# Parked-tile buffers, inner normalisation and a new VectorE order in the last phase of a transformer-layer kernel

### Which function is being tuned?

```python
q = (xf @ w_pq).reshape(t, PEER_HEADS, 2, PEER_HALF)
s = jnp.einsum('thpd,hpkd->thpk', q, sub_keys)
sv, si = lax.top_k(s, PEER_TOPK)
comb = (sv[:, :, 0, :, None] + sv[:, :, 1, None, :]).reshape(t, PEER_HEADS, PEER_TOPK * PEER_TOPK)
gv, gp = lax.top_k(comb, PEER_TOPK)
...
idx = (i1 * PEER_KEYS + i2)
g = jax.nn.softmax(gv, axis=-1)
...
def block(args):
    x_blk, idx_blk, g_blk = args
    u = expert_u[idx_blk]
    a = g_blk * jax.nn.gelu(jnp.einsum('tkd,td->tk', u, x_blk), approximate=False)
    return jnp.einsum('tk,tkd->td', a, expert_v[idx_blk])
...
h = layer_norm(DN_ALPHA * h + ff, ln3_g[l], ln3_b[l])
```

### Which lines change?

- The index of a token tile is computed ahead of the softmax of its weights, for the first tile one step earlier still, the transposes of the index wait for the index alone, and the first gathers are due at step 9 of the first phase in place of step 12.
- In the v phase the dot products are spread over the first 60 expert tiles in place of 64, and the gathered values over tiles 4 to 63 and 68 to 111 in place of all 128.
- The loads get more buffers: four for activations and three for rows of expert_v, in place of two each. Finished token tiles 0 and 1 are parked in DRAM (`kept`), which frees two of the buffers; the first four expert tiles are loaded into buffers of their own.
- The residual of tiles 4 to 7 is loaded into `eo_acc` early and joined to the first addition of each tile.
- In each step VectorE multiplies one expert tile ahead, makes the low parts, and then adds the finished PSUM tile.
- The normalisation of tiles 2, 3, 0 and 1 is done within the last two groups; behind the last group only tiles 4 to 7 are normalised.

```diff
--- before.py
+++ after.py
@@ -1278,7 +1278,7 @@
 def tile_step(j):
     return unit_step(PH * j + PH - 1)
-FIRST_DOT = 12
+FIRST_DOT = 9
 DOTS_A, DOTS_G, DOTS_B = 352, 64, 96
 VALS_A, VALS_G, VALS_B = P, P, 2 * P
 WEIGH_A = 60
@@ -1297,6 +1297,20 @@
 def share(total, parts, n):
     return total * (n + 1) // parts - total * n // parts
+
+LAST_VALS, LN_TILES = 112, GROUPS - 2
+A_SLOTS, V_SLOTS = 4, 3
+
+def dots_b(e):
+    return share(DOTS_B, ETILES // 2 - 4, e) if e < ETILES // 2 - 4 else 0
+
+def vals_b(e):
+    half = ETILES // 2
+    if GE <= e < half:
+        return share(P // 4, half - GE, e - GE)
+    if half + GE <= e < LAST_VALS:
+        return share(P // 4, LAST_VALS - half - GE, e - half - GE)
+    return 0
 gathers = []
 nu = nv = 0
@@ -1316,11 +1330,11 @@
         gathers.append(("v", nv))
         nv += 1
 END_G = len(gathers)
-for n in range(GE * (GROUPS + 1)):
-    for _ in range(share(DOTS_B, ETILES // 2, n) if n < ETILES // 2 else 0):
+for e in range(ETILES + GE):
+    for _ in range(dots_b(e)):
         gathers.append(("u", nu))
         nu += 1
-    for _ in range(4 * share(VALS_B // 4, ETILES, n - GE) if n >= GE else 0):
+    for _ in range(4 * vals_b(e - GE)):
         gathers.append(("v", nv))
         nv += 1
 place = {g: n for n, g in enumerate(gathers)}
...
@@ -1650,12 +1666,19 @@
     keys = kf[:].rearrange("p h q k -> p (h q) k")
     return link(dve.tensor_tensor(pick[:], pick[:], keys.unsqueeze(2).broadcast_to([P, PH * 2, TOPK, TOPK]), ALU.mult))
-def route(j, n):
+def picked(j, n):
     if j >= 1:
         dve.wait_ge(rt_done, j)
     dve.wait_ge(chain, n)
     n = link(dve.tensor_reduce(rt[:, 1:3, :].rearrange("p q (h k) -> p h q k", h=PH),
                                pick[:].rearrange("p (h q) k c -> p h q k c", q=2), AX.X, ALU.add))
+    if j < GT:
+        dve.wait_ge(chain, n)
+        n = link(dve.scalar_tensor_tensor(idx_f[:], rt[:, 1, :], float(KEYS), rt[:, 2, :], ALU.mult, ALU.add))
+        dve.wait_ge(chain, n)
+        dve.tensor_copy(idx[:, j, :], idx_f[:]).then_inc(idx_done, 1)
+
+def route(j):
     dve.wait_ge(exp_done, j + 1)
     m = link(dve.tensor_reduce(gsum[:], gexp[:], AX.X, ALU.add))
     dve.wait_ge(chain, m)
@@ -1664,13 +1687,7 @@
     weight = gw[:, j, :] if j < GT else rt[:, 0, :]
     m = link(dve.tensor_tensor(weight.rearrange("p (h k) -> p h k", h=PH), gexp[:],
                                ginv[:].unsqueeze(2).broadcast_to([P, PH, TOPK]), ALU.mult))
-    if j < GT:
-        n = link(dve.scalar_tensor_tensor(idx_f[:], rt[:, 1, :], float(KEYS), rt[:, 2, :], ALU.mult, ALU.add))
-        dve.wait_ge(chain, n)
-        dve.tensor_copy(idx[:, j, :], idx_f[:]).then_inc(idx_done, 1)
-        dve.wait_ge(idx_done, j + 1)
-    else:
-        dve.wait_ge(chain, m)
+    dve.wait_ge(chain, m)
     dve.sem_inc(route_done, 1)
 def transposed_index(j):
...
@@ -1882,7 +1906,7 @@
 with ExitStack() as stage:
     sb, pb = local(stage)
-    ln = RowNorm("eo_ln", sb, gain, bias, rows=(spreads[:, 0, :], spreads[:, 1, :]))
+    ln = RowNorm("eo_ln", sb, gain, bias, rows=(ring[:, 2, :], ring[:, 3, :]))
     acc = sb("eo_acc", [P, DT, D])
     a_sb, v_sb, g_raw = sb("eo_a_raw", [P, 2, DN]), sb("eo_v_raw", [P, 2, D]), sb("eo_g_raw", [P, 2, NBLK, 2, GBLK])
     a_hi, a_lo = [w[:].rearrange("p (b x) t -> p b x t", b=2) for w in (late_hi, late_lo)]
@@ -1890,12 +1914,35 @@
 ps = [pb(f"eo_ps{i}", D) for i in range(2)]
 def a_raw(e):
-    return a_sb[:, e % 2, :]
+    if e < GE:
+        return v_sb[:, e // 2, e % 2 * DN:(e % 2 + 1) * DN]
+    i = e % A_SLOTS
+    return a_sb[:, i, :] if i < 2 else xg[:, 1, (i - 2) * DN:(i - 1) * DN]
 def v_raw(e):
-    return v_sb[:, e % 2, :]
-
-def whole_row(j):
+    if e < GE:
+        return acc[:, e, :]
+    i = (e - GE) % V_SLOTS
+    return xg[:, 0, :] if i == 0 else v_sb[:, i - 1, :]
+
+def a_loaded(eng, e):
+    if e < GE:
+        eng.wait_ge(first_in[e], 32)
+    else:
+        eng.wait_ge(a_in[e % A_SLOTS], 16 * ((e - GE) // A_SLOTS + 1))
+
+def v_loaded(eng, e):
+    if e < GE:
+        eng.wait_ge(first_in[e], 32)
+    else:
+        eng.wait_ge(v_in[(e - GE) % V_SLOTS], 16 * ((e - GE) // V_SLOTS + 1))
+
+NORM_ORDER = [2, 3, 0, 1, 4, 5, 6, 7]
+
+def whole_row(n):
+    j = NORM_ORDER[n]
+    if j < 2:
+        return ring[:, j, :]
     return xg[:, j, :] if j < GT else acc[:, j - GT, :]
 VAL_TILE = GROUPS // 2
@@ -1908,29 +1955,44 @@
         sp.wait_ge(prod, 2 * (r - 1))
     sp.dma_start(g_raw[:, r % 2, :, :, :], gate_d[:, :, 2 * r:2 * r + 2, :].rearrange("n p e t -> p n e t")).then_inc(g_in[r % 2], 16)
-load_gates(0)
-load_gates(1)
-for e in range(ETILES):
-    if e >= 2:
-        sp.wait_ge(a_lo_done, e - 1)
-    sp.dma_start(a_raw(e), act_d[e, :, :]).then_inc(a_in[e % 2], 16)
-    if e >= 2:
-        sp.wait_ge(v_lo_done, e - 1)
-    sp.dma_start(v_raw(e), v_rows[e, :, :]).then_inc(v_in[e % 2], 16)
-    if e % 2 == 0 and e >= 2 and e // 2 + 1 < ETILES // 2:
-        load_gates(e // 2 + 1)
-for t in range(DT):
-    if t < 2:
-        sp.wait_ge(v_lo_done, ETILES - 1 + t)
+for e in range(GE):
+    sp.dma_start(v_raw(e), v_rows[e, :, :]).then_inc(first_in[e], 16)
+    sp.dma_start(a_raw(e), act_d[e, :, :]).then_inc(first_in[e], 16)
+    if e % 2 == 0:
+        load_gates(e // 2)
+for j in range(2):
+    sp.wait_ge(sum_g, j + 1)
+    sp.dma_start(kept[j * P:(j + 1) * P, :], xg[:, j, :]).then_inc(kept_out[j], 16)
+for e in range(GE, ETILES):
+    if e >= GE + A_SLOTS:
+        sp.wait_ge(a_lo_done, e - A_SLOTS + 1)
+    elif e >= GE + 2:
+        sp.wait_ge(kept_out[1], 16)
+    sp.dma_start(a_raw(e), act_d[e, :, :]).then_inc(a_in[e % A_SLOTS], 16)
+    if e >= GE + V_SLOTS:
+        sp.wait_ge(v_lo_done, e - V_SLOTS + 1)
+    elif e > GE:
+        sp.wait_ge(a_lo_done, 2 * (e - GE))
     else:
-        sp.wait_ge(sum_done, t - 1)
-    sp.dma_start(v_raw(t), resid[(GT + t) * P:(GT + t + 1) * P, :]).then_inc(row_in[t], 16)
-    if t == 1:
+        sp.wait_ge(kept_out[0], 16)
+    sp.dma_start(v_raw(e), v_rows[e, :, :]).then_inc(v_in[(e - GE) % V_SLOTS], 16)
+    if e == GE:
+        load_gates(GE // 2)
+    elif e % 2 == 1 and (e + 1) // 2 < ETILES // 2:
+        load_gates((e + 1) // 2)
+    if e < 2 * GE:
+        t = e - GE
+        sp.wait_ge(v_lo_done, t + 1)
+        sp.dma_start(acc[:, t, :], resid[(GT + t) * P:(GT + t + 1) * P, :]).then_inc(row_in[t], 16)
+    if e == LN_TILES * GE:
         sp.wait_ge(val_done, GT * P // 4)
         ln.load(sp)
-for j in range(TT):
-    sp.wait_ge(ln.ln_done, j + 1)
-    sp.dma_start(dest[j * P:(j + 1) * P, :], whole_row(j)).then_inc(stored, 16)
+        for j in range(2):
+            sp.dma_start(ring[:, j, :], kept[j * P:(j + 1) * P, :]).then_inc(kept_in[j], 16)
+for n in range(TT):
+    j = NORM_ORDER[n]
+    sp.wait_ge(ln.ln_done, n + 1)
+    sp.dma_start(dest[j * P:(j + 1) * P, :], whole_row(n)).then_inc(stored, 16)
 sp.wait_ge(stored, 16 * TT)
@@ -1944,7 +2006,7 @@
 def _(act):
     def split(e):
         b, x = e // GE % 2, e % GE
-        act.wait_ge(v_in[e % 2], 16 * (e // 2 + 1))
+        v_loaded(act, e)
         act.activation(v_hi[:, b, x, :], v_raw(e), ACT.Copy).then_inc(v_hi_done, 1)
         act.wait_ge(prod, e + 1)
         act.activation(a_hi[:, b, x, :], a_raw(e), ACT.Copy).then_inc(a_hi_done, 1)
@@ -1956,16 +2018,21 @@
             hidden_gelu(act, 3)
         for x in range(GE):
             split(q * GE + x)
-    for j in range(TT):
+            if LN_TILES <= q < LN_TILES + GT // 2:
+                j = 2 * (q - LN_TILES) + x // 2
+                if x % 2 == 0:
+                    ln.square_root(act, j)
+                else:
+                    ln.normalise(act, j, whole_row(j))
+    for j in range(GT, TT):
         ln.square_root(act, j)
         ln.normalise(act, j, whole_row(j))
 @block.vector
 def _(dve):
     def multiply(e):
@@ -1981,44 +2048,50 @@
     def add(q, t):
         dve.wait_ge(out_mm[t % 2], 2 * q + t // 2 + 1)
         if q == 0:
-            dve.tensor_copy(acc[:, t, :], ps[t % 2][:]).then_inc(added[t % 2], 1)
+            dve.wait_ge(row_in[t], 16)
+            dve.scalar_tensor_tensor(acc[:, t, :], acc[:, t, :], ALPHA, ps[t % 2][:], ALU.mult, ALU.add).then_inc(added[t % 2], 1)
         else:
             dve.tensor_tensor(acc[:, t, :], acc[:, t, :], ps[t % 2][:], ALU.add).then_inc(added[t % 2], 1)
     done = DOTS_A + DOTS_G
     add_residual(dve, 1)
     spread_weights(dve, 2)
-    for q in range(GROUPS + 1):
+    multiply(0)
+    for q in range(GROUPS):
         if q == VAL_TILE:
             weigh(dve, 3)
         for x in range(GE):
-            if q < GROUPS:
-                multiply(q * GE + x)
+            if q * GE + x + 1 < ETILES:
+                multiply(q * GE + x + 1)
+            low_parts(q * GE + x)
             if q >= 1:
                 add(q - 1, x)
-            if q < GROUPS:
-                low_parts(q * GE + x)
-            if q < VAL_TILE:
-                for _ in range(share(DOTS_B, ETILES // 2, q * GE + x)):
```

(69 more changed lines are left out.)

### What does the profiler show before the change?

How to read it: one execution, slowest core, us unless ns; L and a number is a source line. 1 busy time by engine, 2 the same in 40 slices (tenths; PEclk the granted TensorE clock), 3 DMA queues, 4 the chain that set the end, 5 groups by cost and what they waited for, 6 DMA issues and landing times. The chain is left out here.

```text
span 3705.0 us, 42794 instructions
## 1 busy us (share of the span) xinstructions
PE 3103.8 (84%) x16184; PEld 2401.6 (65%) x16184; DVE 2125.5 (57%) x4487; ACT 1195.2 (32%) x1931; POOL 1444.6 (39%) x1116
## 2 busy tenths in 40 slices
PE   4995989688979899999999997666478778899994
PEld 3874777677768778887777765444256556566663
DVE  4134774215422358988777876666366566555555
ACT  3112551304121134343333334887221121222221
POOL 2101002500210025656767766776444444322222
PEclk9996799798989899999999998888699889999997
DMA  4333012422222368998999998999999999988883
GB/s 153 104 104 119 1 55 88 136 76 87 88 86 80 103 217 335 365 347 333 410 410 410 406 412 323 366 388 384 357 339 327 332 331 338 329 309 307 312 309 142
DMA packets 368045, 937.45 MB, mean 253 GB/s; under 512 B 31440, under 2 KB 130264, under 8 KB 366816
## 3 DMA queue, kind: packets, MB, share of 16 engines
q0 software_dynamic: 147456, 536.94, 38.2%
q1 hardware_dynamic: 220384, 397.77, 30.5%
HBM read 827.60 MB, written 106.98 MB: 252 GB/s over the span
## 5 line engine op out<-in xcount | busy, mean ns | idle before, releaser
L1406 POOL DMA_INDIRECT ex_ring<-in_expert_v,ex_idxT_sb x406 | 448.1, 1104 | 485.3 <-PE ex_ps_v L1431 363.5
L1406 POOL DMA_INDIRECT ex_ring<-in_expert_u,ex_idx_sb x322 | 410.8, 1276 | 427.3 <-DVE ex_hg L1415 239.5
L1415 DVE CUSTOM_DVE_ANT_0 ex_ring<-ex_ring,ex_xg 128x1024 f32<-128x1024 f32 x322 | 384.9, 1220 | 111.7 <-DMA ex_ring<-in_expert_u,ex_idx_sb 83.3
L106 PE MATMUL eo_ps<-eo_v_hi_sb,aT_late_hi 128*128 128x512 f32 x1024 | 409.6, 400 | 46.5 <-DVE aT_late_lo L1979 46.5
L1431 PE MATMUL ex_ps_v<-ex_ring,ex_w_sb 128*32 128x512 f32 x1624 | 267.2, 703 | 191.3 <-DMA ex_ring<-in_expert_v,ex_idxT_sb 147.6
L106 PE MATMUL ex_ps_h<-aT_late_hi,ex_uT_hi_sb 128*128 128x512 f32 x1024 | 414.4, 405 | 12.9 <-ACT ex_act L1559 8.0
L108 PE MATMUL ex_ps_h<-aT_late_hi,ex_uT_lo_sb 128*128 128x512 f32 x1024 | 403.1, 394 | 0.0
L107 PE MATMUL ex_ps_h<-aT_late_lo,ex_uT_hi_sb 128*128 128x512 f32 x1024 | 401.8, 392 | 0.0
L107 PE MATMUL eo_ps<-eo_v_lo_sb,aT_late_hi 128*128 128x512 f32 x1024 | 401.6, 392 | 0.0
L108 PE MATMUL eo_ps<-eo_v_hi_sb,aT_late_lo 128*128 128x512 f32 x1024 | 400.0, 391 | 0.0
L1986 DVE TENSOR_TENSOR eo_acc<-eo_acc,eo_ps 128x1024 f32<-128x1024 f32 x124 | 151.4, 1221 | 419.4 <-PE eo_ps L108 266.1
(11 more groups left out here) (328 smaller groups left out, 6613.6 us busy)
## 6 DMA issues: line engine op xcount, KB each, us to landing
ex_u_raw<-in_expert_u SPq DMA_DIRECT2D x128, 512.0 KB
eo_v_raw<-in_expert_v SPq DMA_DIRECT2D x128, 512.0 KB
act_d<-ex_act SPq DMA_DIRECT2D x128, 256.0 KB
gate_d<-ex_gate SPq DMA_DIRECT2D x8, 4096.0 KB
eo_g_raw<-gate_d SPq DMA_DIRECT2D x64, 512.0 KB
eo_a_raw<-act_d SPq DMA_DIRECT2D x128, 256.0 KB
h_d<-n_row SPq DMA_DIRECT2D x24, 512.0 KB, 2.6
pin_raw<-in_w_in SPq DMA_DIRECT2D x20, 512.0 KB
```

What stands on the lines that cost most here:

```text
L106: pe.matmul(ps, l_hi, r_hi, start=first, stop=False)
L1406: pool.indirect_dma_start(rows(n), None, table, bass.IndirectOffsetOnAxis(at, 0)).then_inc(ring_in[slot[n]], 16)
L1415: dve.tensor_tensor_reduce(out=u, in0=u, in1=xg[:, j, :], scale=1.0, scalar=0.0, op0=ALU.mult, op1=ALU.add, accum_out=hg[:, j, k:k + 1]).t ...
```

### How long did it take before?

| | before |
|---|---|
| median of 3 runs | 3696.43 us (3690.63 to 3697.85) |
| profiled execution, its own time | 3706.79 us |
| span of the profiled execution | 3705.0 us |
| TensorE (PE) busy | 3103.8 us (84%) |
| VectorE (DVE) busy | 2125.5 us (57%) |
| ScalarE (ACT) busy | 1195.2 us (32%) |
| GpSimd (POOL) busy | 1444.6 us (39%) |
| HBM read and written | 827.60 MB and 106.98 MB |

### What happened to the run time?

New time over old: 0.9826, so faster.

| | before | after |
|---|---|---|
| median | 3694.58 us (3690.63 to 3697.85) | 3629.87 us (3626.22 to 3634.42) |
| ratio | 1 | 0.9826, 95% interval 0.9809 to 0.9843 |
| span of the profiled execution | 3705.0 us | 3632.5 us |

The change saves 65 us, 1.7 per cent.

What follows compares the result with a forecast made beforehand. The prediction took DMA to bound the v phase's first half and TensorE its second, with little DMA left. Tail 28, start 6, steps 28 and index 6 gave 68 us off 3694.58: likeliest 3628 us, range 3598 to 3664.

Steps and rivals of the forecast that it cites:

- The order: VectorE's new order in the v phase mostly moves work into idle time ahead of its adds; gain nothing by itself.
- The steps: In the v phase, deeper buffers raise the DMA share from about 0.91 to 0.96; net gain 28 us.
- charge for the parked tiles: In the v phase, parked tiles add 2 MB each way, costing some 12 us.
- The other side: In the v phase, late expert rows delay the add and TensorE; 160 us lost against 68 gained, 3788 us; slower 0.05.
- The tail: Behind the last products, 50 us shrink to 22 through early residual joins and inner normalisation; gain 28 us.
- The earlier index: In the first phase, gathers three steps sooner fill empty DMA time; gain 6 us.
- The start: Ahead of the v phase's first product, 24 us become perhaps 18, as four expert tiles wait for no buffer; gain 6.

### Why the total came out right and its parts did not

**The main cause.** What made the kernel faster is the place of the add in VectorE's step, that is, of the instruction that adds a finished PSUM tile of TensorE into `eo_acc`. It now stands behind the low parts, the two subtractions that TensorE needs ahead of the products of an expert tile. With the add put behind the low parts and nothing else changed, the kernel before went from 3696.0 to 3634.8 us (ratio 0.9841, 0.9809 to 0.9872). The same exchange tells within the changed kernel: with each expert tile multiplied in its own step, it took 3616.5 us with the add behind the low parts and 3697.7 us with the add ahead of them, as slow as before. The whole change ends at 3629.9 us, 5 us from the kernel before with the exchange alone, within the spread of both: all its other parts together brought about nothing.

**How it works**, at the head of a group (four expert tiles, whose products TensorE starts when the low parts of all four are there). The timelines of VectorE and of TensorE, changed kernel with the old order (start, duration, engine, instruction, idle before with its releaser):

```profile
3325.84 1.22 DVE L2054 TENSOR_TENSOR eo_acc<-eo_acc,eo_ps 128x1024 f32<-128x1024 f32 x1 [4.00 <-PE eo_ps L108]
3326.98 1.22 DVE L2044 TENSOR_TENSOR eo_v_lo_sb<-eo_v_raw,eo_v_hi_sb 128x1024 fp32r<-128x1024 f32 x1
3328.11 0.69 DVE L2046 TENSOR_TENSOR aT_late_lo<-ex_xg,aT_late_hi 128x512 fp32r<-128x512 f32 x1
```

```profile
3328.86 0.50 PE L106 MATMUL eo_ps<-eo_v_hi_sb,aT_late_hi 128*128 128x512 f32 x1 [3.05 <-DVE aT_late_lo L2046]
```

VectorE stands at the add of the old group's last tile, idle 4.00 us, until TensorE has finished that tile. Only then come the low parts of the new group's last expert tile. They could have started within 0.7 us of the beginning of that wait: what they wait for, ScalarE's last high part of that tile, started at 3321.88 us and took 0.63. TensorE now waits for them: 1.22 + 1.22 + 0.69 us less the overlaps are the 3.05 us. In the kernel before, a block of gathered values (1.92 us) stands there and covers part of it; TensorE waits 1.20 us:

```profile
3327.17 1.92 PE L1431 MATMUL ex_ps_v<-ex_ring,ex_w_sb 128*32 128x512 f32 x16
3330.29 0.50 PE L106 MATMUL eo_ps<-eo_v_hi_sb,aT_late_hi 128*128 128x512 f32 x1 [1.20 <-DVE aT_late_lo L1979]
```

VectorE and TensorE at the head of a group, kernel before with the add put behind the low parts and nothing else changed:

```profile
3313.88 1.22 DVE L1977 TENSOR_TENSOR eo_v_lo_sb<-eo_v_raw,eo_v_hi_sb 128x1024 fp32r<-128x1024 f32 x1
3315.02 0.68 DVE L1979 TENSOR_TENSOR aT_late_lo<-eo_a_raw,aT_late_hi 128x512 fp32r<-128x512 f32 x1
3317.58 1.22 DVE L1986 TENSOR_TENSOR eo_acc<-eo_acc,eo_ps 128x1024 f32<-128x1024 f32 x1 [1.88 <-PE eo_ps L108]
```

```profile
3317.48 1.92 PE L1431 MATMUL ex_ps_v<-ex_ring,ex_w_sb 128*32 128x512 f32 x16
3319.33 0.50 PE L106 MATMUL eo_ps<-eo_v_hi_sb,aT_late_hi 128*128 128x512 f32 x1
```

VectorE's wait now falls behind the work that TensorE needs: the low parts are done at 3315.70 us, before TensorE has finished the old group. Groups of the second half (the last 16 of the 32 groups) took 26.0 us each in that run, against 27.3 before, and the profile lists no wait of TensorE from 3190 to 3580 us. VectorE takes its instructions strictly in the order of the program in all these timelines. The Trainium skill states in PSUM — Partial Sum Buffer, "Engine vs sequencer instructions", that the queues of ScalarE, VectorE and GpSimd are strictly first in, first out; the timelines of VectorE agree.

In the first half (from the end of the first group to the end of the 16th) the exchange was worth more, 481.3 us against 517.7. There the time came out of TensorE's wait for gathered rows. Waits of the kernel before in its first half (2700.6 to 3218.3 us; total, times, longest):

```profile
POOL ex_ring L1406 <- DVE ex_hg L1415: 174.3, 43, 6.1
...
PE ex_ps_v L1431 <- DMA ex_ring<-in_expert_v,ex_idxT_sb: 99.7, 15, 7.7
```

And of the kernel with the exchange alone in its own (2680.3 to 3161.6 us):

```profile
POOL ex_ring L1406 <- DVE ex_hg L1415: 151.9, 45, 5.7
...
PE ex_ps_v L1431 <- DMA ex_ring<-in_expert_v,ex_idxT_sb: 65.0, 18, 6.8
```

TensorE's wait for gathered rows fell by 34.7 us, of the 36.4 that the half gained. Why the rows come sooner is argued and not shown: GpSimd, which issues the gathers, waited less for the dot products that free its ring slots (the first line of each), and in the old order the low parts stood between a waiting add and these dot products. In the changed kernel, with each tile multiplied in its own step, the same exchange took the first half from 534.1 to 497.0 us by another wait: there TensorE's 32.4 us of waits for low parts went, and its wait for gathered rows rose from 73.8 to 80.2.

**The order "adds nothing by itself": wrong, and the failed step of the prediction.** The prediction set VectorE's new order at nothing. It read VectorE's 419.4 us of idle time ahead of its adds as free time into which other work could move. Idle time of an engine costs nothing where it has nothing else to do. Here the next instructions in the same queue were what TensorE needed, and the place of the add alone was worth 61 us in the kernel before. The changed kernel still has 379.8 us of that idle time. Its amount fell little; what changed is the work that stands behind it.

**The steps gain 28 us through a higher DMA share: wrong.** The prediction let deeper buffers raise the DMA share of the whole phase to 0.96, less a charge for the parked tiles. The second half was bound by TensorE and by its wait for low parts. The share rose there (3400 to 3500 us) from 0.89 to 1.01, but with the gathers packed into fewer steps; with the add last alone, and the gathers spread as before, it was 0.92, and TensorE was as busy (100 of 100 us). In the first half the change left the share at 0.94, and that half took 512.7 us against 517.7. The exchange alone, with the buffers of before, took the share there to 0.97: it followed the order of VectorE's steps, and not the buffers. Deeper buffers brought nothing under the old order, 3697.7 us with four and three of them and 3689.2 with two and two; under the new order they were not tried apart. The charge doesn't hold either: the parked tiles add 1.05 MB each way and not 2 (HBM reads went from 827.60 to 828.65 MB, writes from 106.98 to 108.03), and of the 22 us between the 50 gained and the 28 net, 10 stand on no number. That the first half is not bound by throughput alone shows in the run that left out 15.7 MB of loads there and saved 21 us, where the 340 GB/s of that stretch would have given 46.

**The other side: also the wrong way round.** The prediction feared that the add, once behind the low parts, would come late, with 160 us lost. With two buffers as with four, the kernels with the add last are the fast ones (3634.8, and 3629.9 and 3616.5 us).

**The tail, 28 us: right in kind, with a price within.** The stretch behind the last add fell from 50.7 to 13.2 us, where the prediction expected 22. But the last three groups took 25.5, 29.7 and 24.6 us with four tiles normalised inside, and 21.8 each with the normalisation behind them, so 14.4 us came back, which the prediction did not have. With all eight tiles normalised behind the last group again, the changed kernel took 3642.0 us, 12 more. The four joins fell from 3.27 to 1.22 us each.

**The earlier index, 6 us: right in size, with half of the reason.** Alone on the kernel before it brought 8 us (ratio 0.9975, 0.9961 to 0.9988); undone in the changed kernel it cost 7, an amount that the intervals do not part from nothing. The prediction put it down to gathers that start three steps sooner and fill empty DMA time. The first phase does open at 275 and 361 GB/s in place of 217 and 335. But the first gather is released by the index in both kernels, and what held the index was above all VectorE's wait of 22.0 us for the exponentials, kernel before:

```profile
1355.25 0.29 DVE L1660 TENSOR_REDUCE ex_gsum<-ex_gexp 128x8 f32<-128x128 f32 x1 [22.00 <-ACT ex_gexp L1567]
...
1356.34 0.23 DVE L1670 CAST ex_idx_sb<-ex_idx_f 128x128 uint32<-128x128 f32 x1
```

and after, with the index ahead of it:

```profile
1322.94 0.23 DVE L1679 CAST ex_idx_sb<-ex_idx_f 128x128 uint32<-128x128 f32 x1
```

The index is ready 33 us sooner (26 in the kernel before with the index part alone), and the first gathers start 33 us sooner, but only 8 us of that reach the end. This is again a wait at the head of VectorE's queue with independent work behind it.

**The start, 6 us: nothing.** The prediction expected the time ahead of the first product of the v phase to fall from 24 to 18 us. Those 24 us are counted from the first load of expert rows (2650.9 us); the loads of gates and activations began up to 5 us before it. From the first load of activations to the first product it took 28.0 us before and 28.9 after.

**What the rest of the change cost.** The multiplication one tile ahead costs 13 us: without it, the add still last, the kernel took 3616.5 us. Most of that lies in the first half, 497.0 us against 512.7, where TensorE waited 80.2 us for gathered rows against 89.2 and was busy for 416.6 us against 423.4, at a granted clock of 0.92 against 0.90. Why the rows come later is open; VectorE's instructions are the same there. The kernel before with the exchange alone needs 481.3 us for that stretch, with a wait of 65.0 us, so a further 16 us go to something else in the change, to the packing of gathers into 60 steps, the deeper buffers or the parked tiles and their loads; these were not tried apart. So the total of 3629.9 us came within 2 us of the forecast by luck, through errors that cancel: a gain of 61 us from a part that was set at nothing, 23 from the tail (37.5 less 14.4), 8 from the index, and a loss of about 31 in the first half (512.7 against 481.3 us) that the prediction did not have. These add up to 61 us of the 65 measured.

### What carries over to other kernels?

On an engine that takes its queue in order, put an instruction that waits for a consumer behind the work that the consumer needs next. In the trace, ask of each long wait which instructions stand behind it in the same queue, and whether another engine waits for one of them. Test each part of a bundled change alone: here one exchange of two lines brought nearly the whole gain (61 of 65 us), and one other part, the multiplication ahead, was a loss of 13 us. And take the spread of the kernel before from several executions before a phase of a single trace is explained: the start of this v phase lay 20 us apart in two traces with the same code ahead of it.

### What did the runs show of the hardware?

VectorE slows down beside GpSimd. A low part takes 1.22 us, but 3.36 us when GpSimd's addition of the bias had started just before (timelines of VectorE and of GpSimd, kernel after):

```profile
3561.09 3.36 DVE L2044 TENSOR_TENSOR eo_v_lo_sb<-eo_v_raw,eo_v_hi_sb 128x1024 fp32r<-128x1024 f32 x1
```

```profile
3560.72 2.65 POOL L217 TENSOR_TENSOR ex_xg<-ex_xg,ex_ring 128x1024 f32<-128x1024 f32 x1 [52.71 <-DVE ex_xg L211]
```

GpSimd ends at 3563.37 us and VectorE 1.08 us later, about one undisturbed duration after it. The Trainium skill, SBUF — State Buffer, section "SBUF: two separate sides", says that the two engines hold a shared port pair exclusively for a whole instruction, and that a VectorE operation with two SBUF inputs is blocked by a GpSimd operation that reads SBUF; the trace agrees. It also fits the joins of the residual: 3.27 us each in the kernel before, with both inputs in SBUF and an addition of GpSimd started just before, and 1.22 us in the kernel after, with one input in PSUM and no such addition beside them. That an input in PSUM keeps VectorE clear of GpSimd shows at the end of the kernel after, where an add from PSUM ran wholly within such an addition and kept its 1.22 us:

```profile
3608.40 1.22 DVE L2054 TENSOR_TENSOR eo_acc<-eo_acc,eo_ps 128x1024 f32<-128x1024 f32 x1 [0.88 <-PE eo_ps L108]
```

```profile
3607.28 2.40 POOL L217 TENSOR_TENSOR ex_ring<-ex_ring 128x1024 f32<-128x1024 f32 x1 [13.04 <-DVE ex_ring L211]
```

The collisions are in part the price of the inner normalisation: each made a low part some 2.1 us longer, and just behind two of them TensorE waited 3.87 and 6.05 us for low parts in the last groups.

```profile
3565.11 0.50 PE L106 MATMUL eo_ps<-eo_v_hi_sb,aT_late_hi 128*128 128x512 f32 x1 [3.87 <-DVE aT_late_lo L2046]
3594.84 0.80 PE L106 MATMUL eo_ps<-eo_v_hi_sb,aT_late_hi 128*128 128x512 f32 x1 [6.05 <-DVE aT_late_lo L2046]
```

Behind the wait of 6.05 us TensorE ran at a granted clock of 0.51, the lower of its two levels (1.2 and 2.4 GHz), and did 12 matmuls from 3594 to 3600 us; with the normalisation behind the last group it did 28 in that stretch, at 1.00. This too is part of the price.
